# Transposes in the groups' banks and weights rounded later, at the end of both output projections of a fused hybrid backbone step

## The chip, the cores and the metric

The kernel runs on one core of a Trainium2 chip. Five engines of that core work side by side, each through its own queue in order: TensorE (PE in the profile; PEld is its weight load), VectorE (DVE), ScalarE (ACT), GpSimd (POOL) and SyncE (SP), which here only issues DMA transfers. They meet at semaphores. The metric is the device time in microseconds of one execution; lower is better. The time before is a median of three runs, and the profile is one further execution.

## The reference

One inference step of a two-layer backbone on 640 tokens (128 context tokens and 512 latent ones) of 1024 features, all in float32. Every layer has a mixer and a feed-forward part, each between two norms, with shift, scale and gate from a conditioning vector:

```python
hs = modulate(rmsnorm(xs, norm_mix_pre[layer]), mod_s[0], mod_s[1])
...
ys, _ = even_mixer(hs, state_rglru[:, e], *prm)      # odd layers: windowed attention
...
xs = xs + mod_s[2] * rmsnorm(ys, norm_mix_post[layer])
...
hs = modulate(rmsnorm(xs, norm_ffn_pre[layer]), mod_s[3], mod_s[4])
...
xs = xs + mod_s[5] * rmsnorm(sq_relu_mlp(hs, w_ffn_in[layer], w_ffn_out[layer]), norm_ffn_post[layer])
```

Each mixer ends in an output projection, `@ w_out`, whose rows are then normed, gated and added to `x`; the feed-forward takes the new `x` normed once more. The place where one goes over into the other is what this case is about. The context tokens `xp` go the same way with vectors of their own.

## The kernel before

**Matrix products.** A float32 product is made as three matmuls on rounded halves: every operand is split into a high part, rounded to the format that TensorE takes, and a low part, the remainder. `split3` issues high x high, low x high and high x low (L1663 to L1665). Activations lie transposed, features on the partitions, in HH and HL (8 groups of 128 features, 640 tokens). Weights pass through RAW (two halves of 1 MB, float32, filled by SyncE), and from there in blocks of 128 x 1024 into rings of six blocks, WH (rounded by ScalarE, L923) and WL (remainder by GpSimd, L1223, two instructions a block). A load of SyncE (L881) into a half of RAW waits until GpSimd has made both remainders of the two blocks that lay there; SyncE issues loads in one fixed order, so those behind wait as well.

**Banks.** PSUM has eight banks. Feed-forward tiles use two pairs of banks in turn (`a`), groups of the output projection and of the second feed-forward matrix use banks 4 and 5 in turn (`b`), and everything small, transposes among it, uses banks 6 and 7 in turn (`m`). Each bank is counted by two semaphores of its kind, ready and free.

**Steps.** `schedule()` writes the whole program as a list of steps. Each engine walks through the list and issues its share of each step, so the place of a step in the list sets the order on all engines at once. A step may carry a `split`: the weight blocks that ScalarE rounds and GpSimd takes the remainder of, at the end of that step. The steps of an output projection (`wout`, phases 1 and 3) go by token tiles t = 0 to 4 of 128 tokens; the second half, `nb` = 1, has behind each tile:

- `post`: ScalarE's root, VectorE's reciprocal and the new X (L1374, L1379).
- `pre` and `norm`: ScalarE's sum of squares and root (L984, L985), then VectorE's reciprocal and the normed tile in ACC (L1383, L1384).
- `T`: TensorE transposes the normed tile, 8 matmuls (L1772), four into each of two banks; VectorE applies shift and scale to the first four groups (L1409).
- `cut`: ScalarE applies them to the other four, into HF (L1005), and rounds both halves into HH (L1013, L1015); VectorE takes the first half's remainder (L1419), GpSimd the second's (L1213). HF is one buffer, so ScalarE's part of a cut waits for GpSimd's part of the cut before. For tiles 0 to 2 VectorE leaves its result in the bank and frees it by a write to MARK (L1422) once the remainder is made.

**The closing.** Tiles 3 and 4 are transposed when the projection is over, in `ffn()`. The first feed-forward pair, tiles 0 and 1 of 64 in two layers, is cut by tokens: its first part (256 tokens, already there) fills the time between the transposes, one half-tile before tile 4's and one after tile 3's; then come 16 matmuls for the gates (`mod`, L1714), and the second part (384 tokens), which needs all tokens. ScalarE's share of the pair is a relu out of the bank (L1057), behind which VectorE squares (L1458) and ScalarE rounds (L1063); the relu frees the bank that the next pair needs. The weights of that next pair are blocks 26 and 27 in the first closing, those of the pair after it blocks 28 and 29 (110 to 113 in the second). Before, block 26 is split at the step `norm` of tile 4, block 27 at the `cut` of tile 3, and blocks 28 and 29 at `mod`. Blocks 26 and 27 share one half of RAW, and the load of blocks 28 and 29 goes into the same half.

Of the kernel before, what the change touches and what calls it, by code (L numbers as in the profile page):

```python
# [17 lines left out]
P = 128  # L18
# [19 lines left out]
def schedule():  # L38
# [80 lines left out]
    def P_(ph, t, parts=("post", "pre")):  # L119

        for part in parts:
            if (part == "post" and ph) or (part == "pre" and ph < 4):
                step(part, ph=ph, t=t, yb=n["b"] - 1)
                if part == "pre" and ph != 2:
                    step("norm", ph=ph, t=t)

    def T_(ph, t, cut=True):

        step("T", uses_m=2, ph=ph, t=t, n=tcount[0])
        if cut:  # L130
            cut_()

    def cut_():
        of = next(s for s in reversed(steps) if s["kind"] == "T")
        step("cut", ph=of["ph"], t=of["t"], tm=of["m"], n=tcount[0])
        tcount[0] += 1
# [21 lines left out]
    def ffn(layer, fillers, ahead=None, vec=()):  # L158
# [13 lines left out]
        T_(ph, TT - 2)  # L172
        steps.append(later)
        T_(ph, TT - 1)
# [313 lines left out]
def hybrid_step(nc, A):  # L488
# [5 lines left out]
    with ctx:  # L494
# [397 lines left out]
        def _(act):  # L892
# [32 lines left out]
            for s in STEPS:  # L925
# [68 lines left out]
                elif k == "cut":  # L994

                    ph, t, n_ = s["ph"], s["t"], s["n"]
                    u, v = s["tm"] + 1, min(s["t"], 1)
# [4 lines left out]
                    act.wait_ge(m_ready[u % 2], u // 2 + 1)  # L1002
                    for i in range(4):
                        f = 4 + i
                        ins = nc.scalar.activation(HF[:, f, :], m_bank(u)[:, P * i:P * i + P], ACT.Identity,  # L1005
                                                   scale=MODC[:, layer, off + 1, f, v:v + 1], bias=MODC[:, layer, off, f, v:v + 1])
                    ins.then_inc(m_free[u % 2], 1)
# [3 lines left out]
                    else:  # L1011
                        upto(act, m_free, u - 1)
                    nc.scalar.copy(HH[:, 0:4, cols], first_rows_of(s)).then_inc(h_hi, 1)  # L1013
                    upto(act, m_free, u)
# [214 lines left out]
        def _(dve):  # L1229
# [61 lines left out]
            for s in STEPS:  # L1291
# [108 lines left out]
                elif k == "T":  # L1400
                    ph, t, u0 = s["ph"], s["t"], s["m"]
# [4 lines left out]
                    dve.wait_ge(m_ready[u0 % 2], u0 // 2 + 1)  # L1406
                    for f in range(4):
                        src = m_bank(u0)[:, P * f:P * f + P]
# [4 lines left out]
                    else:  # L1413
                        ins.then_inc(m_free[u0 % 2], 1)
# [241 lines left out]
        def _(pe):  # L1656
# [36 lines left out]
            for s in STEPS:  # L1693
# [69 lines left out]
                elif k == "T":  # L1763
# [3 lines left out]
                    for q in (0, 1):  # L1767
                        u = s["m"] + q
                        m_acquire(u)
                        for i in range(4):  # L1770
                            f = 4 * q + i
                            ins = TR(m_bank(u)[:, P * i:P * i + P], ACC[:, t, P * f:P * f + P], IDN[:, :])  # L1772
                        ins.then_inc(m_ready[u % 2], 1)
# [274 lines left out]
```

## Time and profile before

| | |
|---|---|
| median of 3 runs | 1464.51 us (1463.68 to 1465.94) |
| the profiled execution | 1465.21 us, of which the span is 1463.4 us |
| mean granted TensorE clock | 0.989 |
| TensorE busy | 1405.7 us (96%), 7958 matmuls |
| VectorE / ScalarE / GpSimd busy | 696.2 / 538.6 / 570.5 us (48 / 37 / 39%) |
| the two closings | about 258 to 283 us, and about 999 to 1024 us |

The span runs from the first to the last instruction; the profiled execution's own time has about 1.8 us around it. A share of busy time says little about one place: in a closing all four compute engines take turns, so the timelines of the engines and the chain of waits are read there. In a timeline the brackets at a row's end give the idle time before it and what ended that; matmuls are pipelined, so one starts before the row above has ended, and the distance between starts is the pace.

### The profile page before, as it was taken

To read this page: it belongs to the slowest core of one execution; us is meant where nothing else is said; L and a number is where in the kernel's file an instruction comes from. 1 tells how busy PE (TensorE), PEld (TensorE's weight loads), DVE (VectorE), ACT (ScalarE), POOL (GpSimd) and SP (SyncE) were. 2 spreads that over 40 slices of the span, in tenths; PEclk is the share of its full clock that TensorE was granted. 3 is DMA by queue.
4 is the path that set the end of the run, shared out by engine and by line. 5 is a ranking of instruction groups with operands and counts; after the bars stand their busy time and mean duration, and the time that the engine had idled before them with its cause. 6 is when DMAs were issued, how large, how long until landed. Compare 5 with 4: busy or idle time off the path is not lost.

```text
span 1463.4 us, 19826 instructions
## 1 busy us (share of the span) xinstructions
PE 1405.7 (96%) x7958; PEld 1209.1 (83%) x7958; DVE 696.2 (48%) x1235; ACT 538.6 (37%) x920; POOL 570.5 (39%) x443
## 2 busy tenths in 40 slices
PE   5999999899999999999889999998999999999998
PEld 3876777889899898898767867787988988988986
DVE  4477955532535535535843588526322222222236
ACT  4377816522132132131631367646322312312322
POOL 1431404524244153253422578544342442442440
PEclk8999999999999999999999999999999999999999
DMA  9524263235343234333254200042243212212201
GB/s 352 156 87 144 87 230 116 87 116 103 105 138 116 87 117 131 99 116 116 71 183 163 80 1 1 2 152 78 88 133 97 87 59 86 87 58 86 87 29 72
DMA packets 95027, 153.77 MB, mean 105 GB/s; under 512 B 10764, under 2 KB 49368, under 8 KB 94936
## 3 DMA queue, kind: packets, MB, share of 16 engines
q1 hardware_dynamic: 82432, 145.76, 30.4%
q10 hardware_dynamic: 12504, 6.75, 1.9%
q8 instruction: 63, 1.03, 0.3%
q14 instruction: 28, 0.23, 0.0%
HBM read 149.58 MB, written 2.92 MB: 104 GB/s over the span
## 4 chain that ended last, share of the span: by engine, by line
PE 76%; DVE 8%; POOL 3%; ACT 2%; issue 2%; DMA 1%; DVEq 0%; ACTq 0%; POOLq 0%
PE PS L1663 23%; PE PS L1665 23%; PE PS L1664 23%; PE PS L1976 1%; PE PS L1965 1%; DVE X L1379 1%; PE PS L1714 1%; DVE XCB L745 1%; POOL WL L1223 1%; PE PS L1944 1%; DMA GG<-gates 1%; PE PS L1945 1%; DVE GG L1249 1%; POOL GG L1190 1%; POOL HL L1213 1%
## 5 line engine op out<-in xcount | busy, mean ns | idle before, releaser
L1223 POOL TENSOR_TENSOR WL<-RAW,WH 128x512 fp32r<-128x512 f32 x340 | 463.9, 1399 | 720.0 <-ACT WH L923 702.4
L1663 PE MATMUL PS<-HH,WH 128*128 128x384 f32 (+1 forms) x1152 | 358.8, 311 | 4.6 <-POOL HL L1213 4.1
L1665 PE MATMUL PS<-HH,WL 128*128 128x384 f32 (+1 forms) x1152 | 356.8, 310 | 0.0
L1664 PE MATMUL PS<-HL,WH 128*128 128x384 f32 (+1 forms) x1152 | 356.7, 310 | 0.0
L923 ACT CAST WH<-RAW 128x1024 fp32r<-128x1024 f32 x170 | 169.6, 1047 | 404.7 <-PE PS L1665 322.3
L1663 PE MATMUL PS<-WH,AH 128*128 128x512 f32 x640 | 250.2, 391 | 0.6 <-DVE AL L1439 0.3
L1665 PE MATMUL PS<-WH,AL 128*128 128x512 f32 x640 | 249.5, 390 | 0.0
L1664 PE MATMUL PS<-WL,AH 128*128 128x512 f32 x640 | 249.3, 390 | 0.0
L1663 PEld LDWEIGHTS PS<-HH,WH 128*128 128x128 f32 x1152 | 219.4, 190 | 11.7 <-issue 9.6
L1664 PEld LDWEIGHTS PS<-HL,WH 128*128 128x128 f32 x1152 | 219.7, 191 | 0.6
L1665 PEld LDWEIGHTS PS<-HH,WL 128*128 128x128 f32 x1152 | 219.3, 190 | 0.0
L1458 DVE TENSOR_TENSOR XCB<-XCB 128x640 f32<-128x640 f32 x60 | 70.2, 1171 | 271.3 <-ACT XCB L1057 271.1
L1557 DVE TENSOR_TENSOR ACC<-ACC,PS 128x512 f32<-128x512 f32 x140 | 95.9, 686 | 172.6 <-PE PS L1665 172.6
L1663 PEld LDWEIGHTS PS<-WH,AH 128*128 128x128 f32 x640 | 120.2, 188 | 27.4 <-issue 3.1
L1665 PEld LDWEIGHTS PS<-WH,AL 128*128 128x128 f32 x640 | 120.1, 188 | 25.0
L1664 PEld LDWEIGHTS PS<-WL,AH 128*128 128x128 f32 x640 | 120.2, 188 | 24.3
L1663 PE MATMUL PS<-WH,HH 128*128 128x512 f32 x280 | 113.5, 405 | 6.5 <-POOL HL L1213 4.4
L1665 PE MATMUL PS<-WH,HL 128*128 128x512 f32 x280 | 110.2, 393 | 0.0
L1664 PE MATMUL PS<-WL,HH 128*128 128x512 f32 x280 | 110.1, 393 | 0.0
L1057 ACT ACTIVATE XCB<-PS 128x640 f32<-128x640 f32 x60 | 42.3, 704 | 167.9 <-PE PS L1665 167.8
L1460 DVE TENSOR_TENSOR AL<-XCB,AH 128x640 fp32r<-128x640 f32 x60 | 53.0, 883 | 47.6 <-ACT AH L1063 47.6
L1663 PEld LDWEIGHTS PS<-WH,HH 128*128 128x128 f32 x280 | 53.2, 190 | 23.9 <-issue 10.3
(236 smaller groups left out, 1615.4 us busy)
## 6 DMA issues: line engine op xcount, KB each, us to landing
RAW<-in_w_mod SPq DMA_DIRECT2D x36, 1024.0 KB, 5.1
RAW<-in_w_ffn_in SPq DMA_DIRECT2D x32, 1024.0 KB, 5.5
RAW<-in_w_ffn_out SPq DMA_DIRECT2D x32, 1024.0 KB, 4.8
RAW<-in_w_in_even SPq DMA_DIRECT2D x7, 1024.0 KB, 5.4
RAW<-in_w_qkv SPq DMA_DIRECT2D x6, 1024.0 KB, 5.8
GG<-in_w_mod SPq DMA_DIRECT2D x5, 1024.0 KB, 8.4
EARLY_H<-in_w_mod SPq DMA_DIRECT2D x4, 1024.0 KB, 13.8
RAW<-in_w_out_even SPq DMA_DIRECT2D x4, 1024.0 KB, 5.1
```

What stands on the lines that cost most here:

```text
L745: ins = V_.scalar_tensor_tensor(XC[d][:, dst], XR[:, j, src], w(3 - sh if d == 0 else sh), XC[d][:, dst], ALU.mult, ALU.add)
L923: nc.scalar.copy(ring_view(WH, ld, j), w_view(ld, b)).then_inc(w_hi, 1)
L1057: nc.scalar.activation(XC[0], a_bank(a), ACT.Relu).then_inc(a_free[a % 2], 1)
L1190: nc.gpsimd.tensor_tensor(w, w, inv, ALU.mult).then_inc(p_ready, 1)
L1213: nc.gpsimd.tensor_tensor(HL[:, 4:8, cols], HF[:, 4:8, :], HH[:, 4:8, cols].bitcast(f32), ALU.subtract)\
L1223: ins = nc.gpsimd.tensor_tensor(cut(ring_view(WL, ld, j)), cut(w_view(ld, b)), cut(ring_view(WH, ld, j)).bitcast(f32), ALU.subtract)
L1458: V_.tensor_tensor(XC[1], XC[0], XC[0], ALU.mult).then_inc(sq_ready, 1)
L1460: V_.tensor_tensor(AL[:, slot, :], XC[1], AH[:, slot, :].bitcast(f32), ALU.subtract).then_inc(a_lo, 1)
L1557: V_.tensor_tensor(acc, acc, bank, ALU.add).then_inc(b_free[b % 2], 1)
L1663: MM(out, wh, xh, start=first, stop=False)
L1664: MM(out, wh, xl, start=False, stop=False)
L1665: return MM(out, wl, xh, start=False, stop=last)
```

## The change

Four things move, in both closings:

- The transposes of tiles 3 and 4 go into the `b` banks (4 and 5), which the projection's groups have left, and no longer into the `m` banks. `turned()` gives the bank and its semaphores for either kind.
- The step `norm` of tile 4 goes from its place behind `pre` to behind the `T` of tile 3, ahead of that tile's `cut`.
- The first two weight blocks after the projection (26 and 27, and 110 and 111) are both split at the `cut` of tile 4.
- All later numbers of `m` and `b` banks shift accordingly.

```diff
-                if part == "pre" and ph != 2:
+                if part == "pre" and ph != 2 and (t < TT - 1 or not ph):
                     step("norm", ph=ph, t=t)
...
-    def T_(ph, t, cut=True):
-
-        step("T", uses_m=2, ph=ph, t=t, n=tcount[0])
+    def T_(ph, t, cut=True, groups=False):
+
+        step("T", uses_m=0 if groups else 2, uses_b=2 if groups else 0, ph=ph, t=t, tm=n["m"], tb=n["b"] if groups else None, n=tcount[0])
...
-        T_(ph, TT - 2)
+        T_(ph, TT - 2, cut=False, groups=True)
+        step("norm", ph=ph, t=TT - 1)
+        cut_()
+        later.update(a=n["a"], b=n["b"], m=n["m"])
         steps.append(later)
-        T_(ph, TT - 1)
+        T_(ph, TT - 1, groups=True)
...
-            place = next(k for k in range(i, len(steps)) if steps[k]["kind"] == ("norm", "cut")[rank] and steps[k]["t"] == TT - 1 - rank)
+            place = next(k for k in range(i, len(steps)) if steps[k]["kind"] == "cut" and steps[k]["t"] == TT - 1)
...
+        def turned(s, q):
+
+            if s["tb"] is None:
+                return m_bank(s["tm"] + q), s["tm"] + q, m_ready, m_free
+            return PS[:, 4 + (s["tb"] + q) % 2, :], s["tb"] + q, b_ready, b_free
...
-                        u = s["m"] + q
-                        m_acquire(u)
+                        bank, u, ready, free = turned(s, q)
+                        upto(pe, free, u - 2)
```

The shares of ScalarE and VectorE in `T` and `cut` take their bank and semaphores from `turned()` in the same way.

How the orders of three engines change in the first closing follows; the second reads the same. In the changed kernel the lines stand about ten lower. ScalarE, from the root for tile 4 to the first relu of the feed-forward, before:

```order
L985 ACTIVATE STAT<-STAT,EPSC 128x1
L923 CAST WH<-RAW 128x1024
L1005 ACTIVATE HF<-PS,MODC 128x128 x4
L1013 CAST HH<-HF 128x4x128
L1015 CAST HH<-HF 128x4x128
L923 CAST WH<-RAW 128x1024
L1005 ACTIVATE HF<-PS,MODC 128x128 x4
L1013 CAST HH<-HF 128x4x128
L1015 CAST HH<-HF 128x4x128
L923 CAST WH<-RAW 128x1024 x2
L1057 ACTIVATE XCB<-PS 128x640
```

The same stretch of ScalarE now:

```order
L994 ACTIVATE STAT<-STAT,EPSC 128x1
L1015 ACTIVATE HF<-PS,MODC 128x128 x4
L1023 CAST HH<-HF 128x4x128
L1025 CAST HH<-HF 128x4x128
L1015 ACTIVATE HF<-PS,MODC 128x128 x4
L1023 CAST HH<-HF 128x4x128
L1025 CAST HH<-HF 128x4x128
L932 CAST WH<-RAW 128x1024 x4
L1067 ACTIVATE XCB<-PS 128x640
```

The two single casts, of blocks 26 and 27, now stand behind both cuts and directly ahead of those of blocks 28 and 29, and the relu follows all four.

GpSimd, from the cuts of tiles 0 to 2 on, before:

```order
L1223 TENSOR_TENSOR WL<-RAW,WH 128x512 x48
L1213 TENSOR_TENSOR HL<-HF,HH 128x4x128 x3
L1223 TENSOR_TENSOR WL<-RAW,WH 128x512 x2
L1213 TENSOR_TENSOR HL<-HF,HH 128x4x128
L1223 TENSOR_TENSOR WL<-RAW,WH 128x512 x2
L1213 TENSOR_TENSOR HL<-HF,HH 128x4x128
L1223 TENSOR_TENSOR WL<-RAW,WH 128x512 x124
```

GpSimd now, with the rows on both sides (its WL line is L1233 here, its HL line L1223):

```order
L1233 TENSOR_TENSOR WL<-MX,WH 128x512 x4
L1233 TENSOR_TENSOR WL<-RAW,WH 128x512 x48
L1223 TENSOR_TENSOR HL<-HF,HH 128x4x128 x5
L1233 TENSOR_TENSOR WL<-RAW,WH 128x512 x128
L1223 TENSOR_TENSOR HL<-HF,HH 128x4x128
```

The five remainders of the closing's cuts now follow each other, and the four weight remainders that stood ahead of and between tiles 3 and 4 lead the long row behind them.

VectorE, from the remainder of tile 2 to that of tile 4, before:

```order
L1419 TENSOR_TENSOR HL<-PS,HH 128x4x128
L1422 MEMSET MARK 128x1
L1383 RECIPROCAL STAT<-STAT 128x1
L1384 TENSOR_SCALAR ACC<-X,STAT 128x1024
L1409 TENSOR_SCALAR HF<-PS,MODC 128x128 x4
L1419 TENSOR_TENSOR HL<-HF,HH 128x4x128
```

VectorE now:

```order
L1430 TENSOR_TENSOR HL<-PS,HH 128x4x128
L1433 MEMSET MARK 128x1
L1420 TENSOR_SCALAR HF<-PS,MODC 128x128 x4
L1393 RECIPROCAL STAT<-STAT 128x1
L1394 TENSOR_SCALAR ACC<-X,STAT 128x1024
L1430 TENSOR_TENSOR HL<-HF,HH 128x4x128
```

Tile 4's norm (the reciprocal and the 128 x 1024 product) and tile 3's four modulating steps have changed places. TensorE's and SyncE's orders are unchanged.

## Rows read from the trace of the kernel before

**Rows 1.** Page, part 4: the chain that ended last, shares of the span by engine

```profile
PE 76%; DVE 8%; POOL 3%; ACT 2%; issue 2%; DMA 1%; DVEq 0%; ACTq 0%; POOLq 0%
```

**Rows 2.** Windows over the feed-forwards: stretch, length, PE, PEld, DVE, ACT, POOL busy, PEclk, DMA

```profile
284.00:690.00 406.00, 406.00 (x2333) 367.50 (x2332) 178.01 (x252) 97.60 (x118) 155.09 (x115) 1.00 0.37 114
1025.00:1456.00 431.00, 431.00 (x2420) 391.58 (x2419) 132.73 (x165) 106.40 (x136) 156.56 (x118) 1.00 0.25 80
```

**Rows 3.** Chain of waits, first closing: start us, us, engine, tile, line

```profile
263.67 1.04 ACT WH L923
264.78 2.55 POOL WL L1223 x2
...
269.03 1.51 ACT HF L1005 x4
...
271.64 1.52 POOL HL L1213
```

**Rows 4.** Timeline of PE, first closing: start us, us, instruction, idle before and its releaser

```profile
263.12 1.06 PE L1772 MATMUL PS<-IDN,ACC 128*128 128x128 f32 x8 [1.24 <-DVE MARK L1422]
...
266.90 1.04 PE L1772 MATMUL PS<-IDN,ACC 128*128 128x128 f32 x8
269.33 1.07 PE L1714 MATMUL PS<-RAW,CL 128*32 128x512 f32 x8 [1.39 <-DVE HF L1409]
...
273.29 0.41 PE L1663 MATMUL PS<-HH,WH 128*128 128x384 f32 x1 [2.04 <-POOL HL L1213]
...
279.12 0.33 PE L1663 MATMUL PS<-HH,WH 128*128 128x384 f32 x1
...
283.28 0.28 PE L1663 MATMUL PS<-HH,WH 128*128 128x256 f32 x1
```

**Rows 5.** Timeline of POOL, first closing and the tiles behind it

```profile
262.08 1.31 POOL L1213 TENSOR_TENSOR HL<-HF,HH 128x512 fp32r<-128x512 f32 x1 [4.45 <-ACT HH L1015]
...
268.96 2.52 POOL L1223 TENSOR_TENSOR WL<-RAW,WH 128x512 fp32r<-128x512 f32 x2
...
300.90 5.05 POOL L1223 TENSOR_TENSOR WL<-RAW,WH 128x512 fp32r<-128x512 f32 x4 [7.16 <-ACT WH L923]
```

**Rows 6.** Timeline of SyncE's DMA issues, same stretch

```profile
271.50 0.37 SPq L881 DMA_DIRECT2D RAW<-in_w_ffn_in  x1
271.91 14.13 SPq L881 DMA_DIRECT2D RAW<-in_w_ffn_out  x2
```

**Rows 7.** Timeline of ACT behind the first closing

```profile
278.30 2.00 ACT L923 CAST WH<-RAW 128x1024 fp32r<-128x1024 f32 x2 [6.74 <-DMA RAW<-in_w_ffn_in]
280.20 0.69 ACT L1057 ACTIVATE XCB<-PS 128x640 f32<-128x640 f32 x1
```

**Rows 8.** Timeline of DVE, first closing

```profile
262.92 0.06 DVE L1422 MEMSET MARK<- 128x1 f32 x1
...
263.99 0.75 DVE L1384 TENSOR_SCALAR ACC<-X,STAT 128x1024 f32<-128x1024 f32 x1
264.66 1.36 DVE L1409 TENSOR_SCALAR HF<-PS,MODC 128x128 f32<-128x128 f32 x4
```

**Rows 9.** SyncE's loads of line L881, 225 to 340 us: their time to landing

```profile
DMA to landing us min/median/max: 4.8/5.6/14.1
```

**Rows 10.** Timeline of ACT behind the second closing

```profile
1021.57 0.69 ACT L1057 ACTIVATE XCB<-PS 128x640 f32<-128x640 f32 x1
```

**Rows 11.** Timeline of PE, second closing: the first matmul of feed-forward tile 2

```profile
1024.43 0.28 PE L1663 MATMUL PS<-HH,WH 128*128 128x256 f32 x1
```

**Rows 12.** Windows, part of the second parts, columns as in rows 2

```profile
274.40:277.70 3.30, 3.30 (x12) 3.30 (x12) 0.00 (x0) 0.00 (x0) 0.00 (x0) 0.50 1.03 353
```

**Rows 13.** Timeline of PE ahead of layer 1's first projection

```profile
733.27 0.77 PE L1663 MATMUL PS<-WH,HH 128*128 128x512 f32 x1 [4.43 <-POOL HL L1213]
...
738.52 0.39 PE L1663 MATMUL PS<-WH,HH 128*128 128x512 f32 x1
```

**Rows 14.** Windows: a wait of PE and what followed, columns as in rows 2

```profile
112.40:124.00 11.60, 8.99 (x48) 5.90 (x48) 4.60 (x8) 10.96 (x12) 0.00 (x0) 1.00 0.52 186
```

More of the change, by code:

```diff
@@ L134, in cut_ @@
         of = next(s for s in reversed(steps) if s["kind"] == "T")
-        step("cut", ph=of["ph"], t=of["t"], tm=of["m"], n=tcount[0])
+        step("cut", ph=of["ph"], t=of["t"], tm=of["tm"], tb=of["tb"], n=tcount[0])
         tcount[0] += 1
@@ L996, in _ @@
                     ph, t, n_ = s["ph"], s["t"], s["n"]
-                    u, v = s["tm"] + 1, min(s["t"], 1)
+                    v = min(s["t"], 1)
+                    bank, u, ready, free = turned(s, 1)
                     layer, off = ph // 2, 0 if ph % 2 == 0 else 2
@@ L1001, in _ @@
                     act.wait_ge(mod_done, 2 * ph + 2)
-                    act.wait_ge(m_ready[u % 2], u // 2 + 1)
+                    upto(act, ready, u)
                     for i in range(4):
                         f = 4 + i
-                        ins = nc.scalar.activation(HF[:, f, :], m_bank(u)[:, P * i:P * i + P], ACT.Identity,
+                        ins = nc.scalar.activation(HF[:, f, :], bank[:, P * i:P * i + P], ACT.Identity,
                                                    scale=MODC[:, layer, off + 1, f, v:v + 1], bias=MODC[:, layer, off, f, v:v + 1])
-                    ins.then_inc(m_free[u % 2], 1)
+                    ins.then_inc(free[u % 2], 1)
                     cols = slice(t * P, t * P + P)
@@ L1011, in _ @@
                     else:
-                        upto(act, m_free, u - 1)
+                        upto(act, free, u - 1)
                     nc.scalar.copy(HH[:, 0:4, cols], first_rows_of(s)).then_inc(h_hi, 1)
-                    upto(act, m_free, u)
+                    upto(act, free, u)
                     nc.scalar.copy(HH[:, 4:8, cols], HF[:, 4:8, :]).then_inc(h_hi, 1)
@@ L1400, in _ @@
                 elif k == "T":
-                    ph, t, u0 = s["ph"], s["t"], s["m"]
+                    ph, t = s["ph"], s["t"]
+                    bank, u0, ready, free = turned(s, 0)
                     layer, off = ph // 2, 0 if ph % 2 == 0 else 2
@@ L1405, in _ @@
                         dve.wait_ge(h_lo[0], s["n"])
-                    dve.wait_ge(m_ready[u0 % 2], u0 // 2 + 1)
+                    upto(dve, ready, u0)
                     for f in range(4):
-                        src = m_bank(u0)[:, P * f:P * f + P]
+                        src = bank[:, P * f:P * f + P]
                         ins = V_.tensor_scalar(src if in_bank(s) else HF[:, f, :], src, MODC[:, layer, off + 1, f, v:v + 1],
@@ L1413, in _ @@
                     else:
-                        ins.then_inc(m_free[u0 % 2], 1)
+                        ins.then_inc(free[u0 % 2], 1)
                 elif k == "cut":
@@ L1767, in _ @@
                     for q in (0, 1):
-                        u = s["m"] + q
-                        m_acquire(u)
+                        bank, u, ready, free = turned(s, q)
+                        upto(pe, free, u - 2)
                         for i in range(4):
                             f = 4 * q + i
-                            ins = TR(m_bank(u)[:, P * i:P * i + P], ACC[:, t, P * f:P * f + P], IDN[:, :])
-                        ins.then_inc(m_ready[u % 2], 1)
+                            ins = TR(bank[:, P * i:P * i + P], ACC[:, t, P * f:P * f + P], IDN[:, :])
+                        ins.then_inc(ready[u % 2], 1)
                 elif k == "A":
```

## The prediction, made before the changed kernel was run

> **What bounds the kernel now.** I read four things in this order. The page's chain says that TensorE is the bound: 76% of what ended last is TensorE's own work [rows 1]. The windows over the two feed-forward stages then say how strictly: from 284 to 690 us and from 1025 to 1456 us TensorE is busy in every microsecond, at the full clock [rows 2]. So a delay at the head of such a stretch is kept to its end, and a gain too. What is left to win lies in the gap between the second half of an output projection and the first feed-forward tiles, the closing, which the program passes twice. There the chain of waits leaves TensorE [rows 3]: ScalarE's rounding of weight block 26 at 263.67, GpSimd's remainder of it at 264.78, the modulation of tile 4 at 269.03, GpSimd's remainder of tile 4 at 271.64. TensorE's own timeline of that gap [rows 4] shows three idle times: 1.24 us for the bank of tile 2 (the mark on VectorE), 1.39 us for tile 4's first rows, and 2.04 us for GpSimd's last remainder, after which tiles 0 and 1 get their second part at 273.29. Feed-forward tile 2 follows at 283.28; the 24 matmuls before it take 283.28 - 279.12 = 4.16 us, 0.173 us each.
>
> The last view is the one that decides, and it looks behind the gap. GpSimd finishes block 27 at 268.96 + 2.52 = 271.48 [rows 5], and SyncE issues the load of blocks 28 and 29 at 271.50 [rows 6]: that load waits for its half of RAW, which blocks 26 and 27 hold until their remainders are made. ScalarE then waits 6.74 us for that load, rounds both blocks at 278.30, and only then, at 280.20, makes the relu of tile 0 that frees the bank which tile 2 needs [rows 7]. That relu ends at 280.89, 2.39 us before TensorE asks for the bank at 283.28. This is all the slack there is.
>
> **The change part by part.** The instructions are the same in kind and number; only their places and banks move.
>
> Tile 3 in the groups' banks: those were freed by VectorE's last multiplication, so the 1.24 us wait goes, and tile 3 is transposed at about 263.12 - 1.24 = 261.9 [rows 4]. By itself that is hidden: VectorE comes to tile 3 only behind the mark at 262.92 [rows 8].
>
> Weight rounding moved: ScalarE loses one cast (1.04 us, rows 3) ahead of tile 3's modulation, which starts at 263.67. Tile 4 shows 271.64 - 269.03 = 2.61 us from that start to GpSimd's remainder [rows 3], so GpSimd takes tile 3 at 266.3 rather than behind 2.55 us of block 26. It runs 1.31 us [rows 5] to 1.52 us [rows 3] and ends near 267.8, or later where VectorE works beside it, instead of at 269.0. Tile 4's modulation, which waits for it because there is one buffer HF, moves up by about 1.1 us (0.7 to 1.3), and with it the last remainder and the second part: 272.2 instead of 273.29.
>
> Normalising tile 4 behind tile 3's modulation: VectorE's four steps take 1.36 us and the normalisation 0.75 us [rows 8], so from 262.98 tile 4 is ready at about 265.3. TensorE comes to it at 261.9 + (266.90 - 263.12) = 265.7 [rows 4], behind the half-tile between. Covered, by 0.4 us; if that cover is gone, ScalarE's wait for GpSimd until 267.8 covers a further 1.1 us, as the transposes take 1.0 us.
>
> The filler matmuls for the gates no longer wait for tile 4's bank: their 1.39 us of idle time goes, but they are followed by the wait for GpSimd, so the idle time only moves. It becomes one piece of some 3.8 us before 272.2. Cost and gain zero.
>
> Now the bill. GpSimd has the four remainders of blocks 26 and 27 behind tile 4's, which ends near 273.15 - 1.1 = 272.05. Four undisturbed ones took 5.05 us [rows 5], so RAW comes free at 277.1 instead of 271.48, and the load is issued 5.6 us later. The moved step thus holds SyncE's queue, in which the first feed-forward weights of the second matrix stand next [rows 6]. The load took 278.30 - 271.50 = 6.80 us with that neighbour right behind it, and the neighbour is free to follow at once again, so I take 6.80 us (the shortest of this stretch took 4.8 us, the median 5.6 us, rows 9). Casts at 283.9, relu over at 280.89 + 5.6 = 286.5, tile 2 at about 286.6 instead of 283.28: 3.3 us lost. In the second closing the relu starts at 1021.57 [rows 10] and lasts as long, so it ends at 1027.9, and tile 2, which started at 1024.43 [rows 11], at 1027.95: 3.5 us lost. The 1.1 us won are inside this stall, not beside it: TensorE is merely early for the bank.
>
> The Trainium skill, "DMA: Bandwidth & Descriptors", section "Specifications", gives 358 GB/s from HBM to one core and 0.6 us to the first byte. By that, one load of 1.05 MB would take an estimated 3.5 us if the one behind it took nothing from it, and the stall would be nil. The row's 6.80 us speaks against that here.
>
 That loss stays in the closing but is covered by the new stall: TensorE reaches tile 2 at 272.2 + 10.0 = 282.2 and waits until 286.6, 4.4 us. The stall is itself an idle time, and the clock may fall once more behind it, now on matmuls that nothing hides. The nearest rows: after a wait of 4.43 us twelve matmuls of 512 columns took from 733.27 to 738.52, 5.25 us [rows 13], where the 4/3 of 0.173 us that their columns ask for gives 2.8, so 2.5 us were lost; after the closings' idle time 1.7 us; around a wait of 11.60 - 8.99 = 2.6 us, from 112.4 on, the clock stayed at its upper level [rows 14]. I take 1.7 us, since it comes from these same matmuls, and keep 0 and 2.5 us for the range.
>
> **The sum**: 3.3 + 3.5 + 2 x 1.7 = 10.2 us slower. The profiled execution took 1465.21 us (its span is 1463.4 us), 0.7 us above the median of 1464.51; 1475.4 there, or about 1474.7 us as a median.
>
> **The rivals.**
>
> *Stall without a second fall of the clock*: 6.8 us, 1471.3 us. For it speaks the wait of 2.6 us behind which the clock stayed up; against it that the stall is longer than 4 us.
>
> *The load lands quicker.* By the median of 5.6 us the relu is 1.2 us earlier, the losses are 2.1 and 2.3 us, and with one fall of the clock in two the time is 1470.6 us. Against it speaks that both transfers are issued together as before.
>
> *No change: the stall just closes.* If the load landed by 283.2 - 2.6 = 280.6, 3.5 us after 277.1, the relu would end at 283.2 and tile 2 would start as before: 1464.5 us. It would need the neighbour to take nothing from it; no load of this stretch took under 4.8 us [rows 9].
>
> *Faster: the late load is covered.* The shorter gap alone gives 1.1 us per closing, 1462.3 us. It decides on one point: block 28 must be rounded from 282.2 - 2.7 = 279.5 on (two casts and a relu from 278.30 to 280.89, and 0.1 us to TensorE), so the load must land within 2.4 us of 277.1. For it: the chain of waits names only what the change takes away. The Trainium skill, "Perfetto Trace Analysis", section "Optimizing Tensor Performance", has the rule for this: matmul groups should rotate through different PSUM banks, so that emptying one overlaps the next group. By that rule the time would be 1462.3 us; the trace shows that the banks' own waits (1.24 us) are not what ends last.
>
> *The change doesn't do what it says*: that tile 4's modulation still starts at 269.0, because GpSimd is not sooner with tile 3. Then the load is 1.1 us later still, 2.2 us more in all, 1476.9 us. It lies in the range and counts with the forecast.
>
> **How the numbers follow.** Forecast with its later variant 0.62, stall without the clock 0.18, quicker load 0.11, no change 0.04, faster 0.05. The high end: clock losses of 2.5 us and an advance of 0.7 us give 3.3 + 3.5 + 5.0 + 0.8 = 12.6, and with a little more for remainders that VectorE slows down, 1478. The low end: the quicker load's 4.4 us with a small fall of the clock, 1469.5; below it lie the cases of no change and faster and the lower half of the quicker load, above 1478 very little, together about 0.17. A measurement of this kernel can tell some 0.2% from no change, 2.9 us: slower than that 0.90 (the first two and nearly all of the third), within 0.05, faster 0.05.
>
> **What would show it.** In the changed kernel's timelines: the second parts start about 1.1 us earlier against the projection's end; SyncE's load of blocks 28 and 29 is issued 5 us after the second parts start, instead of 1.8 us before; ScalarE's relu of tile 0 stands behind the two late casts; and TensorE has a wait of 3.5 to 4.5 us ahead of feed-forward tile 2, released by ScalarE, in both closings, with the clock at its lower level behind it. If that wait is missing, or under 1 us, the forecast is wrong at the load. If it is there and the clock stays up, the first rival holds.

## The result, and the profile after

The changed kernel takes 1477.18 us, median of 4 runs (1476.95 to 1477.55), the kernel before 1465.22 in the same comparison (1463.68 to 1466.02). The ratio is 1.0082 with a 95% interval from 1.0069 to 1.0095: slower by 12 us. 1474.7 us was forecast, with a range of 1469.5 to 1478. The profiled execution took 1477.55 us; its span is 1475.7 us against 1463.4 before.

TensorE's share of the chain that ended last hardly moves (76% in [rows 1]), and the feed-forwards are as full as in [rows 2], once tile 2 has started. Page, part 4, of the changed kernel, and the windows over its feed-forwards (stretch, length, PE, PEld, DVE, ACT, POOL busy, PEclk, DMA):

```profile
PE 78%; DVE 6%; ACT 3%; POOL 3%; issue 2%; DMA 2%; DVEq 0%; ACTq 0%; POOLq 0%
```

```profile
293.00:700.00 407.00, 407.00 (x2334) 368.38 (x2333) 179.06 (x253) 97.90 (x118) 157.18 (x116) 1.00 0.37 114
1040.00:1466.00 426.00, 426.00 (x2387) 386.97 (x2387) 128.94 (x163) 105.99 (x135) 154.58 (x116) 1.00 0.25 81
275.00:279.00 4.00, 4.00 (x14) 4.00 (x15) 0.00 (x0) 0.35 (x1) 4.00 (x4) 0.57 0.02 4
289.00:293.00 4.00, 3.52 (x18) 3.55 (x19) 2.82 (x3) 1.55 (x3) 4.00 (x4) 0.57 0.00 0
```

The last two lines are the clock in the first closing: it falls in the second parts, as it did in [rows 12], and a second time behind tile 2's start. The chain of waits of that closing (start us, us, engine, tile, line) stands in place of [rows 3]:

```profile
269.61 1.29 POOL HL L1223
...
270.93 1.51 ACT HF L1015 x4
...
273.53 1.27 POOL HL L1223
274.80 4.96 POOL WL L1233 x4
...
279.78 6.82 DMA RAW<-in_w_ffn_in
...
288.62 0.61 ACT XCB L1067
...
289.48 0.55 PE PS L1674
```

The cast and the remainder that stood ahead of tile 3 and tile 4 are gone from it. Behind tile 4's remainder the chain does not come back to TensorE, as it did before, but runs on through the four weight remainders, the load, the casts and the relu. TensorE's timeline, which answers to [rows 4] and [rows 11]:

```profile
265.07 1.03 PE L1783 MATMUL PS<-IDN,ACC 128*128 128x128 f32 x8
...
268.82 1.03 PE L1783 MATMUL PS<-IDN,ACC 128*128 128x128 f32 x8
...
274.95 0.41 PE L1674 MATMUL PS<-HH,WH 128*128 128x384 f32 x1 [3.24 <-POOL HL L1223]
...
289.48 0.55 PE L1674 MATMUL PS<-HH,WH 128*128 128x256 f32 x1 [4.38 <-ACT XCB L1067]
...
1035.21 0.35 PE L1674 MATMUL PS<-HH,WH 128*128 128x256 f32 x1 [3.38 <-ACT XCB L1067]
```

Tiles 3 and 4 are transposed without a wait; one idle piece of 3.24 us stands ahead of the second parts; and tile 2, which waited for nothing before, waits 4.38 and 3.38 us for the relu. SyncE and ScalarE show why (for [rows 6], [rows 7] and [rows 10]):

```profile
279.78 0.37 SPq L890 DMA_DIRECT2D RAW<-in_w_ffn_in  x1
...
1025.43 0.37 SPq L890 DMA_DIRECT2D RAW<-in_w_ffn_in  x1
```

```profile
270.93 1.51 ACT L1015 ACTIVATE HF<-PS,MODC 128x128 f32<-128x128 f32 x4 [1.39 <-POOL HL L1223]
...
286.63 1.99 ACT L932 CAST WH<-RAW 128x1024 fp32r<-128x1024 f32 x2 [11.28 <-DMA RAW<-in_w_ffn_in]
288.53 0.70 ACT L1067 ACTIVATE XCB<-PS 128x640 f32<-128x640 f32 x1
...
1032.36 1.99 ACT L932 CAST WH<-RAW 128x1024 fp32r<-128x1024 f32 x2 [11.35 <-DMA RAW<-in_w_ffn_in]
1034.26 0.70 ACT L1067 ACTIVATE XCB<-PS 128x640 f32<-128x640 f32 x1
```

GpSimd, for [rows 5], makes the remainders of tiles 3 and 4 and then the four of blocks 26 and 27, behind which the load is issued:

```profile
269.61 1.28 POOL L1223 TENSOR_TENSOR HL<-HF,HH 128x512 fp32r<-128x512 f32 x1 [2.86 <-ACT HH L1025]
273.53 1.27 POOL L1223 TENSOR_TENSOR HL<-HF,HH 128x512 fp32r<-128x512 f32 x1 [2.64 <-ACT HH L1025]
274.76 4.99 POOL L1233 TENSOR_TENSOR WL<-RAW,WH 128x512 fp32r<-128x512 f32 x4
```

VectorE, for [rows 8], gives the point from which two traces can be compared, its mark:

```profile
266.27 0.06 DVE L1433 MEMSET MARK<- 128x1 f32 x1
266.32 1.36 DVE L1420 TENSOR_SCALAR HF<-PS,MODC 128x128 f32<-128x128 f32 x4
...
267.79 0.76 DVE L1394 TENSOR_SCALAR ACC<-X,STAT 128x1024 f32<-128x1024 f32 x1
```

Nothing that the change moves stands ahead of this mark, and yet it is at 266.27 and not at 262.92: 3.35 us of the loss were there before the first closing. So all that follows is counted from the mark of its own closing. The table gives that for every trace taken, in us, for the first and the second closing. "96 more" is the time of the first 96 matmuls from tile 2's start, 14.07 at the full clock; "both" is the sum of mark to tile 2 and 96 more over both closings.

| trace | first mark | mark to load | mark to second part | mark to tile 2 | 96 more | both |
|---|---|---|---|---|---|---|
| before | 262.92 | 8.58, 8.59 | 10.37, 10.38 | 20.36, 20.34 | 14.07, 14.07 | 68.84 |
| before_again | 264.89 | 8.59, 8.59 | 10.38, 10.38 | 18.78, 18.80 | 14.07, 14.06 | 65.71 |
| after | 266.27 | 13.51, 13.49 | 8.68, 8.67 | 23.21, 23.27 | 15.46, 15.65 | 77.59 |
| after_again | 264.14 | 13.51, 13.50 | 8.68, 8.68 | 23.18, 23.27 | 16.77, 16.88 | 80.10 |
| places_only | 263.27 | 14.55, 14.53 | 9.68, 9.67 | 24.07, 24.34 | 15.61, 15.79 | 79.81 |
| places_back | 263.36 | 8.81, 8.80 | 10.60, 10.59 | 20.56, 20.44 | 14.07, 14.07 | 69.14 |
| banks_only | 264.31 | 8.55, 8.55 | 10.34, 10.34 | 20.30, 20.22 | 14.07, 14.06 | 68.65 |
| one_behind | 262.55 | 12.74, 12.75 | 10.40, 10.40 | 22.61, 22.67 | 14.14, 14.13 | 73.55 |
| load_alone | 264.03 | 13.49, 13.53 | 8.67, 8.69 | 21.81, 21.98 | 14.14, 15.64 | 73.57 |
| relu_first | 263.54 | 13.53, 13.53 | 8.66, 8.68 | 17.06, 17.10 | 14.07, 14.07 | 62.30 |
| relu_first_again | 263.75 | 13.52, 13.52 | 8.70, 8.71 | 19.84, 19.71 | 14.06, 14.07 | 67.68 |
| relu_first_old_banks | 262.69 | 14.56, 14.56 | 9.70, 9.70 | 18.12, 18.12 | 14.07, 14.07 | 64.38 |
| relu_first_two_rooms | 264.48 | 12.54, 12.61 | 7.71, 7.72 | 17.68, 16.14 | 14.07, 14.07 | 61.96 |
| old_banks_two_rooms | 265.14 | 14.00, 13.99 | 9.15, 9.14 | 17.57, 17.56 | 14.06, 14.06 | 63.25 |

The order on each engine shows in the columns to the load and to the second part, which agree to a few hundredths between executions of one kernel. The clock and the first mark do not: they differ from execution to execution. From the second closing's 96th matmul behind tile 2's start to the start of TensorE's last matmul it takes 417.67 to 417.69 us in all fourteen traces. For the first pair the parts add up to the spans: 3.35 us ahead of the first mark, 77.59 - 68.84 = 8.75 us in the closings, 0.26 us between them: 12.4 us, where the spans differ by 12.3.

### The profile page after: what moved, and what is told of

It reads as the page before. It is cut to its first block, busy times and chain, and to the rows that moved or that the text cites. A ratio compares the mean times of both kernels' runs of the same rounds, so it can differ in the third digit from the quotient of the medians.

```text
span 1475.7 us, 19826 instructions
## 1 busy us (share of the span) xinstructions
PE 1412.4 (96%) x7958; PEld 1214.1 (82%) x7958; DVE 690.4 (47%) x1235; ACT 538.3 (36%) x920; POOL 568.9 (39%) x443
## 4 chain that ended last, share of the span: by engine, by line
PE 78%; DVE 6%; ACT 3%; POOL 3%; issue 2%; DMA 2%; DVEq 0%; ACTq 0%; POOLq 0%
PE PS L1674 23%; PE PS L1676 23%; PE PS L1675 23%; PE PS L1987 1%; PE PS L1976 1%; PE PS L1725 1%; POOL WL L1233 1%; DVE X L1389 1%; DMA RAW<-in_w_ffn_in 1%; PE PS L1823 1%; PE PS L1955 1%; DMA GG<-gates 1%; PE PS L1956 1%; POOL GG L1200 1%; ACT HF L1015 1%
## 5 line engine op out<-in xcount | busy, mean ns | idle before, releaser
L1233 POOL TENSOR_TENSOR WL<-RAW,WH 128x512 fp32r<-128x512 f32 x340 | 463.4, 1398 | 723.7 <-ACT WH L932 706.2
```

The costliest lines, as they stand in the source:

```text
L1233: ins = nc.gpsimd.tensor_tensor(cut(ring_view(WL, ld, j)), cut(w_view(ld, b)), cut(ring_view(WH, ld, j)).bitcast(f32), ALU.subtract)
```

## The experiments

Each time stands beside runs of the kernel before on the same chip, whose medians were 1465.14 to 1465.6 us.

**The kernel before again (before_again)**, and **the changed kernel again (after_again)**, without an edit, for second traces.

> The kernel before once more, unchanged, for a second trace of it. The changed kernel's trace was 3.35 us late already when DVE read tile 3's banks in the first closing (266.27 against 262.92 us), in code that the change does not touch, with the clock at its lower level near 77 to 81 us and 118 to 122 us. If that belongs to single executions, this trace may show it too: the read of tile 3 anywhere from 262.9 to 266.3, a clock of 0.5 in one of those two stretches, and times spread by some 2 to 3 us. If it belongs to the changed program, this trace reads 262.9 within 0.3 and a clock of 1.0 in both stretches, and the time is 1464.5 within 1.

Measured: 1465.2 us (ratio 0.9999, 0.9990 to 1.0008). Windows of the first trace, then of the second, near 117 us; the last line is the first closing of the second trace:

```profile
116.00:119.00 3.00, 3.00 (x22) 1.59 (x24) 0.49 (x1) 2.96 (x4) 0.00 (x0) 1.00 0.00 0
```

```profile
116.00:119.00 3.00, 3.00 (x8) 1.68 (x7) 0.83 (x1) 2.95 (x4) 0.00 (x0) 0.56 0.00 0
274.00:278.00 4.00, 2.73 (x16) 2.76 (x17) 0.61 (x2) 0.00 (x0) 1.13 (x1) 1.00 0.82 220
```

The same program ran near 117 us at a clock of 1.00 once and 0.56 once, and its first mark came 1.97 us later. In its closings the clock did not fall this time, where [rows 12] has 0.50; mark to tile 2 is 1.58 and 1.54 us shorter for it.

> The changed kernel once more, unchanged, for a second trace. Its first trace had lost 3.3 us before the first closing, with the clock at 0.5 near 78 and near 119 us; the second trace of the kernel before had such a fall near 117 us and the first had none. If these falls belong to single executions, this trace may have none, one or both of them, and its offset to the kernel before at tile 3's read in the first closing lies anywhere from 0 to 3.4 us; the closings lose 4.5 us each again. If they belong to the changed program, both are there and the offset is 3.3 within 0.3.

Measured: 1477.96 us (1.0083, 1.0070 to 1.0096). This trace has one of the two early falls and a first mark of 264.14, 0.75 us ahead of before_again's. The early delay belongs to single executions: in the eight traces with a fall that begins between 114 and 119 us the first mark is at 263.75 to 266.27, in the six without one at 262.55 to 263.54. The waits ahead of tile 2 came back at 4.40 and 4.44 us, and so did the falls behind them, longer than the first time. Per closing 5.6 us went against the first trace of the kernel before and 7.2 us against its second, where 4.5 us were expected:

```profile
286.00:293.00 7.00, 5.68 (x26) 5.71 (x27) 4.40 (x3) 2.94 (x5) 5.74 (x4) 0.53 0.09 10
```

**The later rounding alone (places_only).** The kernel before, with the one line of the weights' place:

```diff
-            place = next(k for k in range(i, len(steps)) if steps[k]["kind"] == ("norm", "cut")[rank] and steps[k]["t"] == TT - 1 - rank)
+            place = next(k for k in range(i, len(steps)) if steps[k]["kind"] == "cut" and steps[k]["t"] == TT - 1)
```

> The kernel before with the later rounding alone: both blocks behind tile 4's cut, banks and normalisation as before. Theory: the load is issued about 5.6 us later than in the kernel before, PE waits about 3.5 to 4.4 us for the relu ahead of tile 2 in both closings, the clock falls behind each (1.65 us), together 9 to 11 us: 1474 to 1476, more than half of the changed kernel's loss in one edit. Rival (the loss comes from the three edits together, or from the banks): under 1468.

Measured: 1477.42 us (1.0088, 1.0075 to 1.0101). TensorE's timeline, tile 2 in both closings:

```profile
287.34 0.55 PE L1663 MATMUL PS<-HH,WH 128*128 128x256 f32 x1 [5.82 <-ACT XCB L1057]
...
1034.44 0.55 PE L1663 MATMUL PS<-HH,WH 128*128 128x256 f32 x1 [6.11 <-ACT XCB L1057]
```

This one line makes the whole loss; the rival said under 1468, the theory 1474 to 1476, 1.4 us too little. The waits were longer than forecast, for two reasons: the clock stayed at 1.00 in the second parts here, so TensorE came to tile 2 sooner, and the load was issued 5.97 us later than in the kernel before, not 5.6. From mark to tile 2 it loses 3.71 and 4.00 us, the changed kernel 2.85 and 2.93: the banks and the moved normalisation give back 0.9 to 1.1 us of what the rounding costs.

**The rounding put back (places_back)**, banks and normalisation kept: the same line of the changed kernel, reversed.

> The changed kernel with the rounding of weight blocks 26, 27 (110, 111) put back where it was, behind tile 4's normalisation and tile 3's cut; banks and the moved normalisation stay. Theory (the late load held the relu): the load of tile 4's weights is issued some 5 us earlier, PE's wait for the relu ahead of tile 2 (4.38 and 3.38 us) is under 0.3, the clock does not fall behind it, and the time is 12 us below the changed kernel's: 1465.2 if the 3.3 us of delay ahead of the closing belong to the program, 1462 if not. Rival (turning the tiles in the groups' banks costs by itself, and so do the moved normalisation and the later part of the closing): the wait goes but the time stays above 1470.

Measured: 1467.44 us (1.0011, 1.0002 to 1.0019). The wait ahead of tile 2 is gone and the clock does not fall there, 10 us of the 12. The two numbers forecast for the time were too low by 2.2 and 5.4 us. GpSimd's and TensorE's timelines show a part of the reason:

```profile
269.66 2.48 POOL L1233 TENSOR_TENSOR WL<-RAW,WH 128x512 fp32r<-128x512 f32 x2
272.34 1.48 POOL L1223 TENSOR_TENSOR HL<-HF,HH 128x512 fp32r<-128x512 f32 x1 [0.20 <-ACT HH L1025]
```

```profile
273.96 0.41 PE L1674 MATMUL PS<-HH,WH 128*128 128x384 f32 x1 [4.85 <-POOL HL L1223]
```

With the remainders of 26 and 27 between those of the tiles, the second part starts 10.60 us behind the mark, against 10.37: what the other two edits win is lost to GpSimd, and their idle time stands in one piece of 4.85 us. That makes 0.2 us per closing. The clock fell in both second parts here, as in the first trace of the kernel before and not in its second (69.14 us in the table's last column, against 68.84 and 65.71); how often it falls in either kernel, and so where the rest of the miss comes from, is not shown.

**The banks alone (banks_only).** The changed kernel with the rounding as before, and:

```diff
-                if part == "pre" and ph != 2 and (t < TT - 1 or not ph):
+                if part == "pre" and ph != 2:
...
-        T_(ph, TT - 2, cut=False, groups=True)
-        step("norm", ph=ph, t=TT - 1)
-        cut_()
+        T_(ph, TT - 2, groups=True)
```

> The kernel before with the turned tiles 3 and 4 in the groups' banks alone: normalisation and rounding as before. Theory: PE's wait of 1.24 us for tile 3's bank goes, but tile 4's second half still comes after POOL's remainder of block 27, so that the second part of tiles 0 and 1 starts within 0.5 us of the kernel before, PE's idle time only moves, and the time is 1465 within 1.5. Rival (a turn that no longer waits for its bank is worth its wait): 1.24 us less in each closing, 1462.5, or 1459 with a clock that no longer falls.

Measured: 1466.71 us (1.0005, 0.9997 to 1.0014): no difference that the noise lets one see, though the time lies 0.2 us above the theory's 1465 within 1.5. TensorE's timeline:

```profile
267.57 1.06 PE L1781 MATMUL PS<-IDN,ACC 128*128 128x128 f32 x8 [0.56 <-DVE HF L1418]
...
274.65 0.57 PE L1672 MATMUL PS<-HH,WH 128*128 128x384 f32 x1 [4.16 <-POOL HL L1221]
```

The 1.24 us wait of [rows 4] is gone; 0.56 us of it come back at tile 4's transposes, behind VectorE, and the rest, with the 1.39 us of [rows 4], ahead of the second part: 0.56 + 4.16 = 4.72 us idle in all, against 1.24 + 1.39 + 2.04 = 4.67. This is the rule that the Trainium skill, "Perfetto Trace Analysis", section "Optimizing Tensor Performance", gives (matmul groups should rotate through PSUM banks), put to work alone; here it was worth nothing, since GpSimd ended last.

**One block behind, one where it was (one_behind).** In the changed kernel:

```diff
-            place = next(k for k in range(i, len(steps)) if steps[k]["kind"] == "cut" and steps[k]["t"] == TT - 1)
+            place = next(k for k in range(i, len(steps)) if steps[k]["kind"] == ("norm", "cut")[rank] and steps[k]["t"] == TT - 1)
```

> The changed kernel with only one of the two blocks behind tile 4's cut: block 26 (110) is rounded behind tile 4's normalisation, ahead of tile 3's cut, and block 27 (111) stays. Theory: POOL's work between tile 4's low rows and the end of the half is one block's 2.5 us and not two blocks' 5.0, so the load is issued 2.5 us earlier against the same PE work, PE's wait for the relu ahead of tile 2 falls from 4.38 and 3.38 to about 1.9 and 0.9, and the time falls by 5 us to 1472 (by more, up to 8.5, if the clock then no longer falls behind the wait). Rival (the wait does not follow the load's issue one to one): 1476 to 1478.

Measured: 1473.3 us (1.0057, 1.0044 to 1.0070). The waits were 1.24 and 1.31 us, and the clock stayed up behind them (14.14 and 14.13 for 96 matmuls). But the reason given was wrong: the load came 12.74 us behind the mark and not 11.0, because block 26's remainder now delays tile 3's and tile 4's on GpSimd, and the second part with it (10.40). TensorE's wait is short mostly because TensorE is late itself: in the first closing it is ready for tile 2 2.5 us later than in the changed kernel's first trace (1.7 us by the second part's later start, 0.8 us by a longer fall of the clock in it), while tile 2 starts only 0.6 us sooner. What does hold one to one is the other end: in the four traces (eight closings) where tile 2 waits for this load beside its neighbour, tile 2 starts 9.5 to 9.9 us after its issue.

**The load by itself (load_alone).** In the changed kernel, on SyncE, before the first block of w_ffn_out:

```diff
+                if ld["kind"] == "w2" and not ld["c"] and not ld["kh"]:
+                    raw_arrived(sp, i - 1)
                 sp.dma_start(raw_dst(i, ld), dram_view(ld)).then_inc(raw_in[RAW_NO[i] % RAWN], 16)
```

> The changed kernel, with the load of w_ffn_out's first block (two DMAs of 1 MB that SP issues 0.41 us behind the load of tile 4's weights) held back on SP until tile 4's weights have landed; nothing else moves. Theory (the load's 6.85 us are two transfers sharing the engines): the load lands 4.8 us or less after its issue, PE's wait for the relu falls by 2 us or more to at most 2.4, and the time by some 4 us to 1473. Rival (6.8 us is what such a load takes by itself): it still lands after 6.8, PE's wait is 4.4 as in the changed kernel, and the time is 1477.

Measured: 1471.83 us (1.0042, 1.0030 to 1.0054). SyncE's and ScalarE's timelines:

```profile
277.52 0.37 SPq L892 DMA_DIRECT2D RAW<-in_w_ffn_in  x1
283.05 7.63 SPq L892 DMA_DIRECT2D RAW<-in_w_ffn_out  x2
```

```profile
282.99 1.99 ACT L934 CAST WH<-RAW 128x1024 fp32r<-128x1024 f32 x2 [9.88 <-DMA RAW<-in_w_ffn_in]
```

The load takes 282.99 - 277.52 = 5.47 us, 5.60 in the second closing, against 6.85 and 6.93 with the neighbour: sharing costs 1.4 us, less than the 2 us expected, and tile 2 comes 1.40 and 1.29 us sooner. It still waits, 1.90 and 3.26 us; behind the first the clock stayed up (14.14 us for 96 matmuls), behind the second it fell (15.64).

**The relu ahead of the late casts (relu_first, relu_first_again).** The changed kernel with the next two blocks rounded behind the relus of tiles 0 and 1:

```diff
+        if steps[i]["kind"] == "B" and steps[i]["what"] == "wout" and steps[i]["nb"] and rank > 1:
+            place = next(k for k in range(i, len(steps)) if steps[k]["kind"] == "A" and steps[k]["parts"] == (1,))
```

> The changed kernel, with the next two blocks (28, 29 and 112, 113: tile 4's weights) rounded on ACT behind the relus of tiles 0 and 1 and no longer ahead of them; blocks 26, 27 stay behind tile 4's cut, so the load is as late as in the changed kernel (issued near 279.8 less whatever the start of the closing shifts). Theory (what PE waited for is the relu standing behind the casts on ACT, not the weights): ACT's wait for the load is off the path, tile 2 follows tile 1 with no wait, at about 285, the clock does not fall there, and 2 x (4.4 + 1.65) = 12 us go: 1465, or 1462 if the delay ahead of the closing is not the program's. Rival (the late load holds PE anyway, at tile 4, whose weights are now rounded later): a new wait of 3 to 5 us ahead of tile 4 near 299, and 1472 to 1477.

> relu_first once more, unchanged, beside the two above on one chip and for a second trace. Its first times ran from 1458.5 to 1466.6 with granted clocks from 0.992 down to 0.987. Theory (the spread is the clock's fall in the closings, which comes in some executions and not in others): a time of 1463 within 1.5 again, below the kernel before by 0.1 to 0.3%, and, if the traced execution is a slow one of it, falls of the clock near 275 and 1016 that the first trace does not have. Rival (the first result was the chip's): a time at or above the kernel before's.

Measured: 1463.21 us (0.9987, 0.9975 to 1.0000), and again 1463.92 us (0.9991, 0.9978 to 1.0004): the loss is gone, and a gain over the kernel before is at the edge of the noise. ScalarE's and TensorE's timelines of the first:

```profile
276.64 0.71 ACT L1069 ACTIVATE XCB<-PS 128x640 f32<-128x640 f32 x1 [4.04 <-PE PS L1678]
...
283.87 2.00 ACT L934 CAST WH<-RAW 128x1024 fp32r<-128x1024 f32 x2 [0.74 <-DMA RAW<-in_w_ffn_in]
```

```profile
280.60 0.28 PE L1676 MATMUL PS<-HH,WH 128*128 128x256 f32 x1
```

The load is as late as in the changed kernel (13.53 us behind the mark), and it costs nothing: tile 2 waits for nothing, and neither does tile 4. About 14 us of the changed kernel's time go by an order on ScalarE alone. The rival, a new wait at tile 4, is out. The second trace has the falls that were expected; its windows over the second parts:

```profile
272.00:278.00 6.00, 5.54 (x17) 5.58 (x18) 0.00 (x0) 0.85 (x1) 5.24 (x5) 0.50 0.01 3
1013.00:1019.00 6.00, 5.63 (x18) 5.66 (x19) 0.00 (x0) 0.77 (x1) 5.15 (x5) 0.50 0.00 0
```

The clock was 1.00 in the first trace's closings, and mark to tile 2 differs by 2.8 and 2.6 us for it.

**The same with the old banks (relu_first_old_banks)**: places_only with the two lines above.

> The kernel before with two edits of order alone: blocks 26, 27 (110, 111) rounded behind tile 4's cut, and the next two blocks behind the relus of tiles 0 and 1, as in relu_first; banks and normalisation stay as before. It tells what the banks and the moved normalisation are worth once the load is off the path. Theory (they bring the second part of tiles 0 and 1 forward by about 0.9 us, the difference that the traces of the changed kernel and of places_only show there): 0.9 us per closing more than relu_first, 1465 against 1463.2, which a time of this spread hardly tells apart; in the trace PE's second part starts about 0.35 us before the kernel before's where relu_first's starts 1.1 before, and PE does not wait ahead of tile 2. Rival (the banks bring nothing, all is the later rounding): the second part starts where relu_first's does, within 0.3 us.

Measured: 1461.54 us (0.9975, 0.9966 to 0.9984). The second part starts 1.0 us later behind the mark than in relu_first (9.70 against 8.66), where the theory says 0.9; both start sooner against the kernel before than forecast (by 0.67 and 1.71 us, for 0.35 and 1.1); but the median is lower than relu_first's, not higher, and the times lie closer (1459.9 to 1463.1, against 1458.3 to 1467.4 in the two sets of relu_first). Here TensorE waits in three pieces, the last of 1.66 us, and the trace has no fall in the closings.

**A room of its own for tile 4's second half**, first on relu_first (relu_first_two_rooms), then on relu_first_old_banks (old_banks_two_rooms); the copy into HH and GpSimd's subtraction read the same room:

```diff
+        def second_half(s):
+            if s["t"] == TT - 1 and s["ph"] % 2:
+                return XCB[:, 0:4 * P].rearrange("p (f n) -> p f n", f=4)
+            return HF[:, 4:8, :]
...
-                    if n_:
+                    if n_ and (t < TT - 1 or not ph % 2):
                         act.wait_ge(h_lo[1], n_)
...
-                        ins = nc.scalar.activation(HF[:, f, :], bank[:, P * i:P * i + P], ACT.Identity,
+                        ins = nc.scalar.activation(second_half(s)[:, i, :], bank[:, P * i:P * i + P], ACT.Identity,
```

> relu_first with a room of its own for the second half of tile 4 (features 4 to 7, in the relu's buffer, which is idle then): ACT's second half of tile 4 no longer waits 1.38 us until POOL has read tile 3's. Theory (the second part of tiles 0 and 1 now hangs on this chain of ACT and POOL): ACT starts about 1 us sooner, POOL's low rows of tile 4 and PE's second part come 1.0 us sooner in each closing, and the time is 2 us below relu_first's: 1461. Rival (DVE's first half of tile 4, which comes 0.5 us behind POOL's low rows of tile 3, or POOL itself is late next): PE's second part moves by under 0.3 us and the time by less than can be told.

Measured: 1459.03 us (0.9965, 0.9952 to 0.9977), the lowest median of all and 2 us below the forecast of 1461; the second part starts 7.71 us behind the mark, 0.95 sooner than in relu_first.

> relu_first_old_banks with the room of its own for tile 4's second half, as in relu_first_two_rooms: of the change it keeps only the later rounding of blocks 26, 27. Theory (with the old banks PE's idle time in the closing stands in two short pieces, and its clock does not fall behind them; with the groups' banks it is one piece of 3.2 us, behind which the clock falls in some executions): ACT's wait of 1.37 us for POOL goes, PE's second part of tiles 0 and 1 starts about 1 us sooner than in relu_first_old_banks in each closing, no fall of the clock near 275 or 1016, and a time of 1459.5, within 0.5 of relu_first_two_rooms or below it, with a narrower spread. Rival (in the old banks DVE's first half of tile 4, held behind its other work, is late next): less than 0.3 us per closing, 1461 to 1461.5.

Measured: 1461.38 us (0.9972, 0.9961 to 0.9983), the rival's number for the time. ScalarE's timeline, tile 4:

```profile
270.26 1.51 ACT L1013 ACTIVATE XCB<-PS,MODC 128x128 f32<-128x128 f32 x4 [0.84 <-PE PS L1780]
```

With the old banks ScalarE waits for TensorE's transposes next, and the second part comes 0.55 us sooner (9.15 against 9.70), between the two forecasts. The clock did not fall in its closings. The intervals of this version, of the one before it and of relu_first_old_banks overlap, so which of the three is best is not shown; all three beat both kernels.

## Why the prediction came out as it did

**What held.** The 1.24 us wait is gone, and alone it is worth nothing (banks_only). Normalising tile 4 later is covered: its transposes do not wait. The filler's idle time only moved (one piece of 3.24 us; 3.8 was forecast). The remainders of blocks 26 and 27 hold RAW (4.99 us; 5.05 was used), the load stands behind them (6.85 and 6.93 us; 6.80), the casts and the relu behind the load (289.48 - 286.63 = 2.85 us; 2.7), and tile 2 waits 4.38 and 3.38 us, 4.40 and 4.44 in the second trace, for a forecast of 3.5 to 4.5 (3.38 is just under it). places_only makes the loss with the rounding alone, and relu_first takes it away without touching the load: both ends of the chain are shown.

**The step "up by about 1.1 us (0.7 to 1.3)" failed in its size**, beyond its own bounds. From the mark, the second part came 10.37 - 8.68 = 1.69 us earlier. Tile 3's modulation and GpSimd's start on it fell where they were put (0.75 and 3.34 us behind the mark; 3.38 was forecast); but GpSimd's two remainders of tiles 3 and 4 took 1.28 and 1.27 us, where I carried the 1.52 us of [rows 3] along, and tile 4's modulation moved by 1.45 us (6.11 to 4.66 behind the mark). So the load was issued 4.93 us later and not 5.6, and the losses at tile 2 were 2.85 and 2.93 us in place of 3.3 and 3.5.

**The clock** fell behind each of the four stalls of the two traces of the changed kernel. The price of 1.7 us lies between the two traces: 15.46 - 14.07 = 1.4 and 1.6 us in the first, 2.7 and 2.8 in the second, a little over the bound of 2.5. What the second parts of the kernel before lost to their fall, from which that price was taken, is 9.99 - 8.40 = 1.6 us by the trace without one (before_again).

**The sum "1475.4 there" failed where it took the rest of the execution as fixed.** The closings cost 8.75 us between the first traces (10.2 was forecast), 14.4 between the second ones (80.10 - 65.71). Of the 5.6 us between these two, 3.1 us are the clock's fall in the second parts, which the sum took as part of the kernel before and which did not come in its second trace (68.84 - 65.71), and 2.5 us the longer falls of the changed kernel's second trace (80.10 - 77.59). The first mark wanders from 262.55 to 266.27 over fourteen traces; the pair that was compared first had nearly the whole of that against it. The medians differ by 12.0 us, 1.8 us more than the sum; the forecast median is missed by 2.5 us, as the kernel before came out 0.7 us higher in the comparison than the 1464.51 us it was built on. That the sum came so near is partly luck: its two stalls were 1.0 us too long together, and the falls of the clock moved the closings by several us between two traces of one kernel.

**The rivals.** "Stall without a second fall" is out for this kernel, though load_alone (1.90 us) and one_behind (1.24 and 1.31) show stalls without one. "The load lands quicker" is out at 6.85 us. "No change" needed 3.5 us for the load; alone it takes 5.47, so that condition is not met even without a neighbour. The Trainium skill, "DMA: Bandwidth & Descriptors", section "Bandwidth", gives 6.15 us as measured for 1 MB from HBM to 128 partitions in a DMA that GpSimd issues. Here, issued by SyncE, it is 5.47 and 5.60 us, nearer to that than to the prediction's estimate of 3.5 us. "Faster" is out: its condition, a load that lands in 2.4 us, is further off still. "The change doesn't do what it says" is out, as tile 4 moved more than forecast.

## What to carry to other kernels

When a step is moved off the path, follow what it releases: here the moved work held a buffer, the buffer a load, and the load, through an in-order engine, a relu that had nothing to do with it. The remedy was not to move the step back but to take the relu out from behind the wait: the late load then cost nothing. And compare two traces from a common event close to the change, not by their spans: here 3.35 us of the first difference lay where nothing had changed.

## What was not expected of the hardware

The clock of TensorE fell at other places in two executions of one program: near 78 us (at 0.50 in the first trace of the changed kernel alone), near 117 us, in the second parts. Of the 28 closings traced, the second part ran through a fall after a last wait of 1.1 to 1.7 us in none of 6, after 2.0 to 2.3 us in 3 of 6, after 3.2 us in 8 of 10, and after 4.1 to 4.9 us in 6 of 6. It cost 1.5 to 1.6 us in the kernel before and up to 2.7 us (8.40 to 11.14 from second part to tile 2 in relu_first). That may be why relu_first, with one wait of 3.2 us, has no better median than relu_first_old_banks although the banks bring 1.0 us in each trace, and why with the room, where the wait is 2.28 us, the banks' version has the lower one. The length of that wait was not changed by itself, so the cause stays open. The Trainium skill, "TensorE: Matmul & The Clock Gate", section "What's actually happening", says that the gate's observation runs freely and does not start anew with the kernel. That would fit falls that come and go between executions; no run here shows the gate's own phase.

A load of 1 MB with the next one issued 0.41 us behind it took 6.85 and 6.93 us from issue to ScalarE's cast; with the next one held back until it had landed, 5.47 and 5.60 us. So the neighbour cost 1.3 to 1.4 us, and most of the time is the load's own.
